# Memory's parts loaded early into B's buffers, key units ahead of the ssd projection, value units in halves

## The chip, the cores and the metric

The kernel runs on the 8 cores of one Trainium2 chip. Every core computes 64 of the 512 prompt tokens and one of the 8 sample tokens; no core sends anything to another. The metric is the device time of the slowest core, in microseconds (us).

## What is computed

One layer of a hybrid decoder, cut to what matters here:

```python
u = rmsnorm(h); z, xBC, dt, pool_in, gate_a, gate_b = split(u @ w_in)
act = silu(causal_conv4(xBC));  xs, B, C = split(act)          # 4 groups of 8 heads
y, state = ssd_scan(xs, softplus(dt), A, B, C) + d_skip * xs    # recurrence S = exp(dt A) S + dt x B^T
y = group_rmsnorm(y * silu(z)) @ w_ssd_proj                     # 2048 -> 1024
merged = sigmoid(gate_a) * y + sigmoid(gate_b) * pooled(pool_in)
x = x + merged @ w_o
k, v = mem @ w_xk, mem @ w_xv                                   # 256 memory tokens, 4 heads of 256
x = x + attention(rmsnorm(x) @ w_xq, k, v) @ w_xo               # sample rows use cached keys and values
x = x + relu(rmsnorm(x) @ w_up)**2 @ w_down
```

The keys and values of the memory, the states and the conv and pool edges are outputs too. All arithmetic is float32.

## The kernel before

**Units.** All weights come as 93 units of 128 x 2048 numbers (1 MB each), in one fixed order, from SyncE's DMA queue (line 456) into a ring of five raw buffers; the load of unit u waits until TensorE is done with unit u-5. Float32 precision is had from two parts: ScalarE rounds the unit to its high part (`split_hi`, line 388, into one of three `w_hi` buffers, so unit u waits for TensorE to be done with u-3), and VectorE subtracts to get the low part in place (`split_lo`, line 399). TensorE then makes three products, high by high, high by low and low by high. ScalarE and VectorE go two units ahead (AHEAD = 2): in their step u of the loops they split unit u+2, and other work of step u stands around it in a fixed order written out by hand.

**Order of the units.** 0 to 11 are B, C and x of the scan, convolved over all tokens (line 657). Then come z (12 to 19), pool_in (20 to 23), gate a (24 to 27), gate b (28 to 31), the pool weights pw (32, line 862), key units 0 to 2 (33 to 35, line 877), the ssd projection (36 to 43), key unit 3 (44), w_o (45 to 48), value units 0 and 1 (49, 50, line 892), w_xq (51 to 54), value units 2 and 3 (55, 56), w_xo (57 to 60), w_up (61 to 76) and w_down (77 to 92). Plain units run through `stream` (line 754), with the core's 66 token rows as the stationary operand and 512 columns per matmul.

**Own groups.** The scan's output of the core's own tokens is made group by group, between the units of z, pool_in and gate a: `own_weights(g)` after unit OWN_W[g] (TensorE line 783, ScalarE's exponential line 1114, VectorE lines 1432 and 1434, which release `mw_ready`), `own_outputs(g)` after the unit behind it (TensorE lines 793, 795, 799), and `own_finish(g)` on VectorE (lines 1442 to 1451) a step later. At the steps of STATE_AT the sample's state is scaled on ScalarE and updated and read on VectorE (`state_step`, lines 1459 and 1465); GpSimd loads and stores it (lines 501, 506). `pooled` (line 816) and `sample_y` (line 826) follow in gates a and b.

**Memory.** `mem_raw` and its two parts lie in the region of the conv and scan temporaries (r_t), so GpSimd may load it only when the four own groups are done (`y_ready`, `end_ready`, line 551). ScalarE makes the high part at its step U_YS + 1 (line 1153), ahead of the split of unit 33 in its order, and GpSimd the low part (line 556). The keys `k_t` and values `v_tok` lie in the region of B's channels and the first states (r_s), which also gives the last four raw buffers of the up projection (`more_raw`).

**Merge and attention.** VectorE multiplies gate a with the ssd projection and adds (lines 1545 and 1548, `m_ready`); TensorE turns the rows (`turn_rows`, line 917), runs two dummy matmuls (`keep_warm`, line 911), then w_o. `residual` (line 1562) adds x, the rows are turned and split (`residual_parts`, lines 1570 and 1575), then w_xq. GpSimd loads the cached keys and values (lines 573 and 574) once TensorE is done with w_o.

Of the kernel before, what the change touches and what calls it, by code (L numbers as in the profile page):

```python
# [169 lines left out]
def build(nc, a, o):  # L170
    with ExitStack() as ctx:
# [410 lines left out]
        def _(pe):  # L582
# [298 lines left out]
            def values(v):  # L881

                u = U_V[v]
                wait_parts(pe, u)
# [1 line left out]
                pe.wait_ge(pair_free[k_pair], freed)
                for j in range(2):
                    for k in range(KT):
                        hi, lo = (w[:, slot, k * 256:(k + 1) * 256] for w, slot in ((w_hi, u % HRING), (w_lo, u % RING)))
                        mh, ml = (m[:, k, j * P:(j + 1) * P] for m in (mem_hi, mem_lo))  # L890
                        for n, (m, w) in enumerate(((mh, hi), (mh, lo), (ml, hi))):
                            last = nc.tensor.matmul(pairs[k_pair][:, j, 0:XD], m, w, start=(k == 0 and n == 0),  # L892
                                                    stop=(k == KT - 1 and n == 2))
                last.then_inc(step_done, 1)
# [877 lines left out]
```

## Time and profile before

| | us |
|---|---|
| median of 3 runs | 534.42 (533.43 to 535.54) |
| the profiled execution, its own time | 535.33 |
| its span on the slowest core (3) | 533.4 |
| spans of the cores | 524.5 to 533.4 |
| TensorE busy | 487.3 (91%) |
| VectorE busy | 385.0 (72%) |
| ScalarE busy | 278.9 (52%) |
| GpSimd busy | 33.9 (6%) |
| read from and written to memory | 105.39 MB and 4.95 MB, 207 GB/s over the span |

The time of an execution is about 1.9 us more than the span of its slowest core. Times inside the kernel are counted from the start of the span.
### The profile page before, as it was taken

How to read it: one execution, taken by the hardware profiler on the slowest of the kernel's cores; microseconds unless marked ns; L12 is line 12 of the kernel's file. 1: busy time of each engine (PE TensorE's matmuls, PEld its weight loads, DVE VectorE, ACT ScalarE, POOL GpSimd, SP SyncE). 2: the span in 40 equal slices, each digit the busy share in tenths (PEclk: the TensorE clock that was granted, in tenths of full speed). 3: DMA queues.
4: the chain of work that ended last, by engine and by line, in shares of the span. 5: the costliest groups of instructions: out<-in, count | busy, mean ns of one | idle time of the engine just before them, and what ended most of it. 6: DMA issues, size and time to landing. Idle time of an engine off the chain costs nothing.

```text
span 533.4 us, 6906 instructions; the slowest of 8 cores (524.5 to 533.4 us)
## 1 busy us (share of the span) xinstructions
PE 487.3 (91%) x2856; PEld 361.9 (68%) x2856; DVE 385.0 (72%) x421; ACT 278.9 (52%) x321; POOL 33.9 (6%) x52
## 2 busy tenths in 40 slices
PE   6889799799999999879984899899799999999994
PEld 6889699798989765434553885659477555555552
DVE  0989728978585895987983767767551479999883
ACT  2945625534242575604574645565552468777661
POOL 0010000000000305220003000010000000000000
PEclk9789969999999999959998799999999999999998
DMA  7940602222222378767999249979967899999920
GB/s 196 326 163 10 228 0 83 81 80 80 79 80 80 113 245 252 236 158 203 235 307 319 92 181 301 342 255 312 352 217 229 273 333 340 351 346 345 347 116 20
DMA packets 17097, 110.78 MB, mean 208 GB/s; under 512 B 2050, under 2 KB 2322, under 8 KB 4650
## 3 DMA queue, kind: packets, MB, share of 16 engines
q1 hardware_dynamic: 14189, 99.91, 57.0%
q0 software_dynamic: 1792, 8.46, 4.8%
q10 hardware_dynamic: 1085, 1.97, 1.6%
q8 instruction: 22, 0.36, 0.3%
q14 instruction: 9, 0.07, 0.0%
HBM read 105.39 MB, written 4.95 MB: 207 GB/s over the span
## 4 chain that ended last, share of the span: by engine, by line
PE 68%; DVE 13%; DMA 9%; ACT 5%; issue 3%; POOL 0%; ACTq 0%; DVEq 0%; POOLq 0%
PE pair L754 30%; PE pair L657 15%; DVE w_lo L399 5%; PE pair L877 5%; DMA w_raw<-in_weights 4%; PE pair L892 3%; PE aux L684 3%; DMA mem_raw<-in_mem_t 3%; DVE hbuf L1330 2%; ACT w_hi L388 2%; DMA dtw<-in_w_dt 2%; PE pair L615 2%; PE aux L673 2%; PE pair L960 1%; PE aux L946 1%
## 5 line engine op out<-in xcount | busy, mean ns | idle before, releaser
L399 DVE TENSOR_TENSOR w_lo<-w_raw,w_hi 128x2048 fp32r<-128x2048 f32 x76 | 176.3, 2325 | 52.4 <-ACT w_hi L388 51.8
L388 ACT ACTIVATE w_hi<-w_raw 128x2048 fp32r<-128x2048 f32 x76 | 145.1, 1910 | 51.4 <-PE pair L754 26.0
L657 PE MATMUL pair<-u_hi,w_hi 128*128 128x258 f32 x288 | 61.0, 294 | 1.8 <-DVEq L1321 1.8
L657 PE MATMUL pair<-u_hi,w_lo 128*128 128x258 f32 x288 | 59.3, 288 | 0.0
L657 PE MATMUL pair<-u_lo,w_hi 128*128 128x258 f32 x288 | 59.2, 288 | 0.0
L657 PEld LDWEIGHTS pair<-u_hi,w_hi 128*128 128x128 f32 x288 | 45.8, 195 | 3.8 <-issue 3.5
L1330 DVE SCALAR_TENSOR_TENSOR hbuf<-cbuf,params,hbuf 128x512 f32<-128x512 f32 x60 | 44.9, 748 | 3.0 <-ACT hbuf L1033 0.9
L657 PEld LDWEIGHTS pair<-u_hi,w_lo 128*128 128x128 f32 x288 | 46.1, 195 | 0.0
L657 PEld LDWEIGHTS pair<-u_lo,w_hi 128*128 128x128 f32 x288 | 45.9, 195 | 0.0
L399 DVE TENSOR_TENSOR more_lo<-more_raw,w_hi 128x2048 fp32r<-128x2048 f32 x16 | 36.4, 2290 | 5.4 <-ACT w_hi L388 5.1
L754 PE MATMUL pair<-w_hi,act_hi 128*66 128x512 f32 x112 | 36.0, 403 | 3.0 <-DVE w_lo L399 3.0
L388 ACT ACTIVATE w_hi<-more_raw 128x2048 fp32r<-128x2048 f32 x16 | 30.7, 1916 | 10.6 <-PE pair L754 10.6
L754 PE MATMUL pair<-w_hi,act_lo 128*66 128x512 f32 x112 | 35.7, 401 | 0.0
L1039 ACT ACTIVATE tbuf<-hbuf 128x512 f32<-128x512 f32 (+1 forms) x24 | 13.7, 570 | 36.0 <-DVE hbuf L1330 36.0
L877 PE MATMUL pair<-mem_hi,w_hi 128*128 128x256 f32 x64 | 19.2, 301 | 10.9 <-DVE w_lo L399 10.9
L754 PE MATMUL pair<-w_hi,u_hi 128*66 128x512 f32 (+1 forms) x80 | 26.9, 418 | 0.0
L1318 DVE TENSOR_TENSOR cbuf<-pair,rstd_w 128x516 f32<-128x516 f32 x20 | 13.8, 691 | 17.2 <-PE pair L657 17.0
L754 PE MATMUL pair<-w_hi,u_lo 128*66 128x512 f32 (+1 forms) x80 | 25.8, 405 | 0.0
L754 PE MATMUL pair<-w_lo,u_hi 128*66 128x512 f32 (+1 forms) x80 | 25.8, 405 | 0.0
L754 PE MATMUL pair<-w_lo,act_hi 128*66 128x512 f32 x80 | 25.3, 398 | 0.0
L754 PEld LDWEIGHTS pair<-w_hi,act_hi 128*66 128x66 f32 x112 | 14.9, 138 | 14.8 <-DVE w_lo L399 3.1
L1032 ACT ACTIVATE edge<-cbuf 128x4 f32<-128x4 f32 x20 | 4.1, 204 | 38.3 <-DVE cbuf L1318 38.3
(309 smaller groups left out, 887.7 us busy)
## 6 DMA issues: line engine op xcount, KB each, us to landing
w_raw<-in_weights SPq DMA_DIRECT2D x76, 1024.0 KB, 8.8
more_raw<-in_weights SPq DMA_DIRECT2D x16, 1024.0 KB, 10.0
x_raw<-in_x_t SPq DMA_DIRECT2D x4, 516.0 KB, 12.4
w_raw<-in_weights SPq DMA_DIRECT2D x2, 512.0 KB, 11.5
s_state<-in_state POOLq DMA_DIRECT2D x4, 256.0 KB, 4.3
out_state_new<-s_state POOLq DMA_DIRECT2D x4, 256.0 KB, 7.8
out_state_end<-s_fin ACTq DMA_DIRECT2D x4, 256.0 KB, 8.9
mem_raw<-in_mem_t POOLq DMA_DIRECT2D x1, 1024.0 KB, 14.4
```

What stands on the lines that cost most here:

```text
L388: nc.scalar.activation(w_hi[:, u % HRING, :], raw_slots[slot_of(u)], ACT.Copy).then_inc(hi_ready, 1)
L399: eng.tensor_tensor(lo_slots[slot_of(u)], raw_slots[slot_of(u)], w_hi[:, u % HRING, :].bitcast(F32), ALU.subtract).then_inc(lo_p if u in L ...
L615: last = nc.tensor.matmul(pairs[k_pair][:, h, 0:HALF], w, x[:, k, h * HALF:(h + 1) * HALF], start=(k == 0 and n == 0), stop=(k == KT - 1 a ...
L657: last = nc.tensor.matmul(pairs[k_pair][:, h, 0:HALF], w, act[:, k, h * HALF:(h + 1) * HALF], start=(k == 0 and n == 0), stop=(k == KT - 1 ...
L673: nc.tensor.transpose(aux[0:m, t % 2, n * P:(n + 1) * P], src[:, c:c + m], ident)
L684: last = nc.tensor.matmul(aux[:, 3, :], b_tok[0:m, g, n, :], xdd[0:m, n, g * GW:(g + 1) * GW], start=(n == 0), stop=(n == 3))
L754: ins = nc.tensor.matmul(out, x[:, k, :], w[:, cols[h]], start=(first and i == 0 and n == 0), stop=(last_unit and i == 1 and n == 2))
L877: last = nc.tensor.matmul(pairs[k_pair][:, j, 0:MEM], w, m[:, k, :], start=(k == 0 and n == 0), stop=(k == KT - 1 and n == 2))
L892: last = nc.tensor.matmul(pairs[k_pair][:, j, 0:XD], m, w, start=(k == 0 and n == 0), stop=(k == KT - 1 and n == 2))
L1039: nc.scalar.activation(tbuf[t % 2][:, 0:n], hbuf[t % 2][:, 0:n], ACT.Tanh).then_inc(tanh_done, 1)
L1318: nc.vector.tensor_tensor(halves(cbuf[t % 2][:, TAPS - 1:TAPS - 1 + COLS]), pairs[k_pair][:, :, 0:HALF], halves(rstd_w[:]), ALU.mult).then ...
L1330: ins = nc.vector.scalar_tensor_tensor(out=h, in0=src[:, k:k + n], scalar=params[:, w:w + 1], in1=h, op0=ALU.mult, op1=ALU.add)
```

## The change

The memory's raw and low parts move to B's channels (r_s) and its high part to B's tokens; the keys and the cached values move to r_t. GpSimd issues the memory's load behind `own_prepare(2)`; ScalarE makes its high part at step 24 (MEM_AT) and VectorE, no longer GpSimd, its low part at step 25. The own groups go from units 17, 20, 22, 24 to 17, 20, 23, 26; the state steps from 18, 20, 26, 28 to 20, 23, 26, 29; `pooled` from 27 to 29 and `sample_y` from 29 to 31. Key unit 3 goes ahead of the ssd projection (units 33 to 36, ssd 37 to 44). Value unit 0 goes between ssd and w_o (45), value unit 1 behind w_o (50). Value units 0 to 2 are computed in halves, the first half ahead of `turn_rows` and the second behind it; the `keep_warm` behind the first turn is gone. GpSimd's loads of the cached keys and values wait for the first ssd unit instead of the last w_o unit, behind the wait for the merge that stands ahead of them in both. The loads of the up projection wait for the last value unit instead of the store of the keys. `residual` and the parts of x stand in new places of VectorE's and ScalarE's orders.

```diff
-U_SSD = U_PW + 4
+U_SSD = U_PW + 5
 U_O = U_SSD + 9
-U_Q = U_O + 6
+U_Q = U_O + 5
-U_K = (U_PW + 1, U_PW + 2, U_PW + 3, U_O - 1)
-U_V = (U_Q - 2, U_Q - 1, U_XO - 2, U_XO - 1)
-OWN_W = (U_Z + 5, U_Z + 8, U_Z + 10, U_Z + 12)
-STATE_AT = (U_Z + 6, U_Z + 8, U_Z + 14, U_Z + 16)
-U_POOLED, U_YS = U_GA + 3, U_GB + 1
+U_K = (U_PW + 1, U_PW + 2, U_PW + 3, U_PW + 4)
+U_V = (U_O - 1, U_Q - 1, U_XO - 2, U_XO - 1)
+OWN_W = (U_Z + 5, U_Z + 8, U_Z + 11, U_Z + 14)
+STATE_AT = (U_Z + 8, U_Z + 11, U_Z + 14, U_Z + 17)
+MEM_AT = U_Z + 12
+U_POOLED, U_YS = U_GB + 1, U_GB + 3
...
-        k_t = at("k_t", [P, KT, MEM], r_s)
+        mem_raw = at("mem_raw", [P, KT, MEM], r_s)
+        mem_lo = at("mem_lo", [P, KT, MEM], r_s, R32)
+        mem_hi = at("mem_hi", [P, KT, MEM], r_s + 24576, R32)
-        vs_tok = at("vs_tok", [P, 2, D], r_s + 24576)
-        mem_raw = at("mem_raw", [P, KT, MEM], r_t)
-        mem_lo = at("mem_lo", [P, KT, MEM], r_t, R32)
-        mem_hi = at("mem_hi", [P, KT, MEM], r_t + 8192, R32)
+        k_t = at("k_t", [P, KT, MEM], r_t)
+        vs_tok = at("vs_tok", [P, 2, D], r_t + 8192)
...
                 if u == U_UP + 1:
-                    sp.wait_ge(k_out, 16)
-                if u == U_UP + 2:
+                    sp.wait_ge(step_done, steps_to(U_V[3]))
+                if u == U_UP + 3:
                     sp.wait_ge(pv_mm, 1)
-                if u == U_UP + 3:
                     sp.wait_ge(v_out, 16)
... (GpSimd)
             own_prepare(2)
+            pool.dma_start(mem_raw[:], a["mem_t"]).then_inc(mem_in, 16)
             own_to_end(2)
             store_state(0)
             own_prepare(3)
+            own_to_end(3)
             store_state(1)
-            own_to_end(3)
...
-            pool.wait_ge(y_ready, GROUPS)
-            pool.wait_ge(end_ready, GROUPS)
-            pool.dma_start(mem_raw[:], a["mem_t"]).then_inc(mem_in, 16)
-            split_lo(nc.gpsimd, U_PW - 1)
-            pool.wait_ge(mem_hi_s, 1)
-            nc.gpsimd.tensor_tensor(mem_lo[:], mem_raw[:], mem_hi[:].bitcast(F32), ALU.subtract).then_inc(mem_lo_s, 1)
...
-            pool.wait_ge(step_done, steps_to(U_V[0] - 1))
+            pool.wait_ge(step_done, steps_to(U_SSD))
+            pool.wait_ge(y_ready, GROUPS)
             pool.dma_start(ks_t[:], a["keys_t"]).then_inc(cache_in, 16)
             pool.dma_start(vs_tok[:], a["values"]).then_inc(cache_in, 16)
... (TensorE)
             keys(0)
             keys(1)
+            keys(2)
             ... # turn of y
-            keys(2)
+            keys(3)
             job(U_SSD, (yt_hi, yt_lo), "ssd", units=8)
-            keys(3)
+            values(0, 0)
             pe.wait_ge(m_ready, 1)
             turn_rows(ga, 0, m_mm)
-            keep_warm(3, 2)
+            values(0, 1)
             job(U_O, act_parts[0], "o", halves_ready=(m_lo, 1))
-            values(0)
+            values(1, 0)
             pe.wait_ge(x_res, 1)
             turn_rows(x_own, 1, x_mm)
-            values(1)
+            values(1, 1)
             job(U_Q, act_parts[1], "q", halves_ready=(x_lo, 1))
-            values(2)
+            values(2, 0)
             pe.wait_ge(q_ready, 1)
             turn_rows(q_rows, 0, q_mm)
+            values(2, 1)
... (VectorE)
+                if u == MEM_AT + 1:
+                    dve.wait_ge(mem_hi_s, 1)
+                    nc.vector.tensor_tensor(mem_lo[:], mem_raw[:], mem_hi[:].bitcast(F32), ALU.subtract).then_inc(mem_lo_s, 1)
...
-            for u in range(U_O, U_V[0]):
+            for u in range(U_O, U_V[1]):
                 split_lo(nc.vector, u + AHEAD)
...
-            residual("o", U_V[0] - 1, 0)
-            split_lo(nc.vector, U_V[0] + AHEAD)
+            residual("o", U_V[1] - 1, 0)
+            split_lo(nc.vector, U_V[1] + AHEAD)
             residual_parts(0, C_GX)
-            split_lo(nc.vector, U_V[1] + AHEAD)
             row_norm(0)
```

## Rows read from the trace of the kernel before

**Rows 1.** Timeline of TensorE, 230 to 341 us: start, length, work, idle before
```profile
230.13 1.97 PE L793 MATMUL aux<-xdt,mw 64*64 64x64 f32 x16 [4.84 <-DVE mw L1434]
...
255.25 1.14 PE L793 MATMUL aux<-xdt,mw 64*64 64x64 f32 x16
...
258.38 0.68 PE L754 MATMUL pair<-w_hi,u_hi 128*66 128x512 f32 x2
...
273.43 3.65 PE L826 MATMUL aux<-consts,y_s 128*2 128x128 f32 x32 [1.48 <-POOL y_s L553]
...
282.60 0.28 PE L862 MATMUL pair<-w_hi,d_hi 128*66 128x256 f32 x1
295.74 0.58 PE L877 MATMUL pair<-mem_hi,w_hi 128*128 128x256 f32 x1 [10.16 <-DVE w_lo L399]
...
316.32 0.65 PE L754 MATMUL pair<-w_hi,yt_hi 128*66 128x512 f32 x2 [0.41 <-issue]
...
340.77 0.39 PE L877 MATMUL pair<-mem_hi,w_hi 128*128 128x256 f32 x1 [0.73 <-DVE w_lo L399]
```

**Rows 2.** Windows, slowest core: length, busy (x) per engine, clock, DMA share, GB/s
```profile
220.00:240.00 20.00, 15.16 (x50) 7.63 (x49) 18.33 (x30) 6.95 (x9) 4.22 (x6) 0.69 0.74 190
...
273.00:285.50 12.50, 12.07 (x80) 8.69 (x80) 7.07 (x4) 3.79 (x2) 0.34 (x2) 1.00 0.97 279
...
295.70:310.00 14.30, 14.26 (x113) 14.26 (x113) 7.89 (x5) 6.44 (x6) 0.55 (x1) 0.87 0.29 104
...
372.00:388.00 16.00, 12.95 (x50) 7.20 (x49) 8.39 (x6) 8.25 (x5) 0.00 (x0) 0.90 1.01 351
```

**Rows 3.** The chain that ended last, in order of time: start, length, what
```profile
251.39 1.00 PE aux L783 x2
...
272.57 14.45 DMA mem_raw<-in_mem_t
...
310.12 5.80 PE pair L877 x48
...
349.07 11.09 PE pair L754 x48
...
383.74 4.53 PE pair L754 x12
```

**Rows 4.** Timeline of VectorE, 214 to 229 us
```profile
214.29 1.13 DVE L1459 SCALAR_TENSOR_TENSOR s_state<-bc_s,xdt_s,s_state 128x128 f32<-128x128 f32 x4
...
217.16 2.28 DVE L399 TENSOR_TENSOR w_lo<-w_raw,w_hi 128x2048 fp32r<-128x2048 f32 x1
219.36 0.68 DVE L1442 TENSOR_TENSOR xdt<-xs_own,params 64x512 f32<-64x512 f32 x1
...
223.31 2.42 DVE L399 TENSOR_TENSOR w_lo<-w_raw,w_hi 128x2048 fp32r<-128x2048 f32 x1
...
226.78 1.13 DVE L1459 SCALAR_TENSOR_TENSOR s_state<-bc_s,xdt_s,s_state 128x128 f32<-128x128 f32 x4
...
228.79 0.68 DVE L1432 TENSOR_TENSOR xdt<-xs_own,dtk 64x512 f32<-64x512 f32 x1
```

**Rows 5.** Timeline of ScalarE, 329 to 380 us
```profile
329.42 1.92 ACT L388 ACTIVATE w_hi<-w_raw 128x2048 fp32r<-128x2048 f32 x1 [1.44 <-DMA w_raw<-in_weights]
...
339.60 1.91 ACT L388 ACTIVATE w_hi<-w_raw 128x2048 fp32r<-128x2048 f32 x1 [1.21 <-DMA w_raw<-in_weights]
...
373.82 1.92 ACT L388 ACTIVATE w_hi<-w_raw 128x2048 fp32r<-128x2048 f32 x1 [0.99 <-DMA w_raw<-in_weights]
379.45 1.91 ACT L388 ACTIVATE w_hi<-w_raw 128x2048 fp32r<-128x2048 f32 x1 [3.71 <-DMA w_raw<-in_weights]
```

**Rows 6.** Timeline of VectorE, 345 us, and of GpSimd, 349 and 360 us
```profile
345.00 1.22 DVE L1548 TENSOR_TENSOR ga<-ga,gb 66x1024 f32<-66x1024 f32 x1
...
349.28 0.53 POOL L570 DMA_DIRECT2D row_gain<-in_norm_final  x1
360.46 0.58 POOL L573 DMA_DIRECT2D ks_t<-in_keys_t  x1 [10.64 <-PE pair L754]
```

More of the change, by code:

```diff
@@ L145, in lo_count @@
     return pool, sum((v in LO_POOL) == pool for v in range(u + 1))
-PAIR_USES = ([f"t{t}" for t in range(T_B, T_C)] + ["c"] + [f"t{t}" for t in range(T_X, TILES)] + ["z0", "z1", "pu", "ga", "gb", "pw", "k0", "k1", "k2", "ssd", "k3", "o", "v0", "v1",
+PAIR_USES = ([f"t{t}" for t in range(T_B, T_C)] + ["c"] + [f"t{t}" for t in range(T_X, TILES)] + ["z0", "z1", "pu", "ga", "gb", "pw", "k0", "k1", "k2", "k3", "ssd", "v0", "o", "v1",
                                                "q", "v2", "v3", "pv", "xo", "up0", "up1", "up2", "up3", "down"])
@@ L559, in _ @@
             pool.dma_start(o["pool_rows"], pu[:]).then_inc(pu_out, 16)
+            store_state(3)
+            pool.wait_ge(st_read, GROUPS)
+            nc.gpsimd.tensor_tensor(y_s[:, :, 0], y_s[:, :, 0], tmp_s[:, 0:XT], ALU.add).then_inc(ys_ready, 1)
             pool.wait_ge(pool_mm, 1)
@@ L879, in keys, with values @@
                 last.then_inc(step_done, 1)
-            def values(v):
+            def values(v, j):
                 u = U_V[v]
-                wait_parts(pe, u)
                 k_pair, freed = pair_of(f"v{v}")
[L886 to L894, printed above, removed]
+                if j == 0:
+                    wait_parts(pe, u)
+                    pe.wait_ge(pair_free[k_pair], freed)
+                for k in range(KT):
+                    hi, lo = (w[:, slot, k * 256:(k + 1) * 256] for w, slot in ((w_hi, u % HRING), (w_lo, u % RING)))
+                    mh, ml = (m[:, k, j * P:(j + 1) * P] for m in (mem_hi, mem_lo))
+                    for n, (m, w) in enumerate(((mh, hi), (mh, lo), (ml, hi))):
+                        last = nc.tensor.matmul(pairs[k_pair][:, j, 0:XD], m, w, start=(k == 0 and n == 0),
+                                                stop=(k == KT - 1 and n == 2))
+                if j == 1:
+                    last.then_inc(step_done, 1)
             keys(0)
             keys(1)
+            keys(2)
             pe.wait_ge(yn_ready, 1)
@@ L948, in _ @@
             last.then_inc(sc_mm, 1)
-            values(3)
+            values(3, 0)
+            values(3, 1)
             pe.wait_ge(sc_exp, 1)
@@ L1102, in gate, with keys_out, values_out @@
                 nc.scalar.activation(rows(dst), both(k_pair), ACT.Tanh, scale=stats[0:R, ST_INVH:ST_INVH + 1]).then_inc(signal, 1)
+            def keys_out(v):
+                k_pair, _ = pair_of(f"k{v}")
+                act.wait_ge(step_done, steps_to(U_K[v]))
+                nc.scalar.activation(k_t[:, 2 * v:2 * v + 2, :], pairs[k_pair][:, :, 0:MEM], ACT.Copy).then_inc(pair_free[k_pair], 1)
+            def values_out(v):
+                k_pair, _ = pair_of(f"v{v}")
+                act.wait_ge(step_done, steps_to(U_V[v]))
+                nc.scalar.activation(v_tok[:, :, v * XD:(v + 1) * XD], pairs[k_pair][:, :, 0:XD], ACT.Copy).then_inc(pair_free[k_pair], 1)
             act.dma_start(x_own[:], a["x_own"]).then_inc(own_in, 16)
[L1105 removed]
+            for u in range(U_Z, U_SSD):
+                if u - 1 in U_K:
+                    keys_out(U_K.index(u - 1))
                 n = u - U_Z
@@ L1148, in _ @@
                     nc.scalar.activation(eight(d_hi[:]), turned_bank(1), ACT.Copy).then_inc(pool_hi, 1)
+                if u == MEM_AT:
+                    act.wait_ge(mem_in, 16)
+                    nc.scalar.activation(mem_hi[:], mem_raw[:], ACT.Copy).then_inc(mem_hi_s, 1)
+                if u == U_PW:
+                    gate(gb[:], "gb", U_PW - 1, gb_ready)
+                    act.wait_ge(gb_ready, 1)
+                    act.sem_inc(pair_free[pair_of("gb")[0]], 1)
                 if u == U_YS + 1:
@@ L1189, in _ @@
                 nc.scalar.activation(four(act_parts[0][0], b), turned_four(0, b), ACT.Copy, scale=0.5).then_inc(m_hi, 1)
-            keys_out(3)
-            act.wait_ge(pair_free[pair_of("k3")[0]], pair_of("k3")[1] + 1)
-            act.sem_inc(k_ready, 1)
-            for u in range(U_O, U_V[1]):
+            values_out(0)
+            for u in range(U_O, U_V[1] + 1):
                 split_hi(act, u + AHEAD)
@@ L1479, in minus @@
                 nc.vector.tensor_tensor(eight(lo), bank, eight(hi).bitcast(F32), ALU.subtract).then_inc(signal, 1)
-            for u in range(U_Z, U_PW + 1):
+            for u in range(U_Z, U_SSD):
                 n = u - U_Z
@@ L1487, in _ @@
                     own_weights(g)
-                if u == U_PW:
+                if u == U_K[3]:
+                    dve.wait_ge(yt_mm, 1)
+                    for b in range(4):
+                        last = nc.vector.tensor_tensor(y_t[:, 4 * b:4 * b + 4, :], aux[:, b, 0:4 * R].rearrange("p (k r) -> p k r", r=R),
+                                                       params[:, C_SSD + 4 * b:C_SSD + 4 * b + 4].unsqueeze(2).to_broadcast([P, 4, R]), ALU.mult)
+                    last.then_inc(yt_t, 1)
+                if u == U_PW + 1:
                     k_pair, _ = pair_of("pw")
@@ L1700, in weight_units @@
         by_row(w_in[:, 0:D_INNER]), by_row(w_in[:, OFF_POOL:OFF_GA]), by_row(w_in[:, OFF_GA:OFF_GB]), by_row(w_in[:, OFF_GB:]),
-        pool_w, keys[0:3], by_row(w["w_ssd_proj"][0]), keys[3:4], by_row(w["w_o"][0]), values[0:2],
+        pool_w, keys, by_row(w["w_ssd_proj"][0]), values[0:1], by_row(w["w_o"][0]), values[1:2],
         by_row(w["w_xq"][0]), values[2:4], by_row(w["w_xo"][0]), by_row(w["w_up"][0]), by_row(w["w_down"][0])])
```

47 lines of the change are left out of this document (11 added, 36 removed).

## Prediction, made before the changed kernel was run

> **What bounds the kernel now.** The page says TensorE is busy for 91% of the span, so the first question is where it stands still, and the second where it runs at 1.2 GHz instead of 2.4. I read TensorE's timeline for its idle brackets, then the windows for the clock, then the timelines of the engines that release it. Between z and w_xq there are three costs. At 225.3 TensorE stands 4.84 us for `mw` of own group 1 [rows 1], and the granted clock of 220 to 240 us is 0.69, which is (1 - 0.69) x 20 / 0.5 = 12.4 us at the lower level [rows 2]. At 285.6 it stands 10.16 us for the first key unit [rows 1]. The releaser named is the split of unit 33, but that split stands in ScalarE's order behind `mem_hi`, and that waits for the memory's load, which the chain of waits shows for 14.45 us from 272.57 on [rows 3]; it may only start when the own groups are done. The clock of the next window is 0.87, 3.7 us at the lower level [rows 2], a loss of 1.9. In w_xq TensorE is busy for 12.95 of 16 us with clock 0.90 [rows 2]: 3.05 us idle and 3.2 us at the lower level, a loss of 1.6. From w_up on it never waits, so the earlier weight loads there are worth nothing.
>
> **The own groups.** VectorE sets the pace here. Prices from its timeline, start to start: a split 2.2, `own_finish` 3.95 (219.36 to 223.31), `state_step` 2.0 (226.78 to 228.79) to 2.87 (214.29 to 217.16), `own_weights` 1.3 (228.79 to TensorE's 230.13) [rows 1, 4]. On TensorE: a plain unit 11.09 / 4 = 2.77, a key unit 5.8, `own_weights` 1.0 [rows 3], `own_outputs` 258.38 - 255.25 = 3.1 [rows 1]. The first state step leaves the place ahead of `mw` 1, and takes the place of the second, so `mw` 1 is ready 2.87 earlier, at 227.3; the wait from 225.3 shrinks to 2.0. From there VectorE has, up to `mw` 3: six splits (units 23 to 28) 13.2, two `own_finish` 7.9, two state steps 4.0, two `own_weights` 2.6, the memory's low part 2.2 (a split's shape, new here), and about 1.0 of waiting for ScalarE, which now has the memory's high part: 30.9, so `mw` 3 at 258.2. Its `mw` 2 comes at 227.3 + 4.4 + 3.95 + 2.2 + 2.0 + 1.3 = 241.2. TensorE is ready for that at 227.3 + 3.1 + 3 x 2.77 + 1.0 = 239.7 and waits 1.5; it is ready for group 3 at 241.2 + 3.1 + 3 x 2.77 + 1.0 = 253.6 and waits 4.6. So "spread" does not free TensorE: VectorE's list, one split longer and with all four state steps behind `mw` 0, is the bound. From the outputs of group 3 to pw there were 282.60 - 255.25 = 27.35 us with six units and 1.8 of waits, 1.48 of them for `y_s` [rows 1]; now four units and no wait: 27.35 - 5.5 - 1.8 = 20.0, pw at 278.2.
>
> The clock decides what this is worth. The 4.84 us wait left TensorE slow for some 10 us of work, a loss of about 5.5. The 4.6 us wait should do the same; as less work stands behind it I take 4 (0 to 5.5). The 2.0 us wait may cost nothing, or what the idle time in w_xq cost, 1.6: I take 0.8. So pw starts at 283.0 against 282.60 before: the own section gives nothing. The bounds are 278.2 and, with a second long slow stretch, 287.
>
> **The memory.** Its load is issued near 211 and needed at ScalarE's step 24, near 240. It took 14.45 us beside other loads [rows 3], so even twice that is hidden. Its high part costs ScalarE 1.9 and its low part is counted above. Splits 33 to 35 are then ready before the key units. Key unit 0 starts 3.0 behind pw, at 286.0, not 295.74. Four key units are 23.2 and the turn of y 1.0, with 0.4 of issue: ssd starts at 310.6, against 316.32 with three key units done. The chain for the turn (`y_all`, squares, root, scale) is some 13 us and lies beside three key units, 17.4. This is the gain: 10.2 of wait and 1.9 of clock.
>
> **ssd and the merge.** The loads set the pace here: ScalarE's splits come (339.60 - 329.42) / 3 = 3.4 us apart, each released by a load [rows 5], against 2.77 on TensorE. Ring and order are the same, so the 24.45 us from 316.32 to 340.77 [rows 1] stay: value unit 0 starts at 335.0. The merge was ready at 346.22 [rows 6], 29.9 behind ssd's start; VectorE does it behind the split of one more unit, which is late by the same loads, so 340.5 now. Half a value unit ends at 337.9, and TensorE waits 2.6. This wait is new: a whole key unit, 5.8, used to cover the merge. The turn is 0.6, the second half 2.9 (it replaces the dummy matmuls, and hides the parts of the merge): w_o starts at 344.1 and ends at 355.2. The new wait's clock costs 0 to 1.6, I take 0.8: 356.0.
>
> The Trainium skill, HBM Reference, "Specifications (TRN2)", gives each core of a busy pair about 358 GB/s, 2.9 us for a unit. By it ssd would be nearly paced by TensorE and this wait 0.5 shorter; the rows' 3.4 are slower than that, and the sum goes by the rows.
>
> **w_o to w_xq.** GpSimd issued the cached keys 11.2 us behind the load of the final gain [rows 6], because it waited for w_o. Now nothing holds it, and 2 MB come inside w_o, not behind it. Beside them weight units came 379.45 - 373.82 = 5.6 apart instead of 3.4 [rows 5]. `residual` now stands behind the split of unit 51, and the parts of x behind that of unit 52; before it was one unit less each. Unit 50's load starts at the end of value unit 0 (344.9), is split on ScalarE from 352 and on VectorE by 356.1: value unit 1 has its first half by 359. Unit 51 is split from 357.6 to 361.8, `residual` is 1.2: ready at 363.0, a wait of 4.0. The turn and second half end at 366.4. Unit 52 is split from 363.2 to 367.4, the parts take 1.5: w_xq starts at 368.9, a wait of 2.5. With 11.1 for four units and 1.2 for the clock behind the longest wait (0 to 4), w_xq ends at 381.2. Before it ended at 383.74 + 4.53 = 388.27 [rows 3]. These waits are where over half of the gain goes. If the cached values' load should be spread so that 51 and 52 come 3.4 apart, they shrink by some 4; if each takes 7.5 they grow by 4.
>
> **The rest.** In value unit 2 the turn of q now lies inside it, and ScalarE copies its result ahead of its part of the turned q: the scores start 0.6 later than they would. The first loads of w_up go earlier past the stores of keys and values; they are due 15 us later, cost 0. GpSimd's stores of states are one group later; the last waits for nothing on the path.
>
> **The sum.** 388.27 - 381.2 - 0.6 = 6.5 us from 535.33, 528.8. But core 3 was the slowest by 3.5 us, and its loss of 1.6 in w_xq was its own bad luck, as the clock of w_xq says; the slowest core of the changed kernel will be another, so I give these 1.6 back: 530.4. Against the median of 534.42 that is 0.75% faster. A difference of under 0.5% (531.7 to 537.1) can hardly be told from none.
>
> **Rivals.**
> A. *Forecast*, 527 to 532: chance 0.45.
> B. *The clock stays up at the new waits.* The short ones are below 3 us, as the 1.48 us wait for `y_s`, with no clock lost in its window [rows 2]. Then 4 + 0.8 + 0.8 + 1.2 = 6.8 are not paid: 523.6. Against it speaks the 4.84 us wait, so like the one of group 3. Chance 0.15.
> C. *The loads eat the gain.* The cached keys and values in w_o slow units 51 and 52 to 7.5 us each: +4, 534.4. For it: DMA at share 1.01 in w_xq [rows 2]. Against: the same 2 MB fell on two value units before, and the forecast has them at 5.6 already. Chance 0.22.
> D. *Slower: TensorE's clock.* There are six new waits of 1.5 to 4.6 us. If the ones of 2.0 and 2.6 us each bring the 12 us of lower level that the 4.84 us wait brought, group 1 costs 5.5 instead of 0.8, the merge likewise, and the parts of x 3 more: +12.4, 542.8. It decides from 6.7 us more than forecast. The Trainium skill, TensorE: Matmul & The Clock Gate, "HAM oscillation — how this bites in real kernels", says a wait between bursts makes TensorE start each next burst cold; the 0.69 after the 4.84 us wait agrees, the 1.48 us wait does not. Chance 0.15.
> E. *The change does not do what it says*, the memory's parts still come late: then the 12 us stay and the waits come on top, 542. The load has 29 us. Chance 0.03.
>
> **How the numbers follow.** Below 531.7 lie nine tenths of A and all of B: 0.56. Within 0.5%: a tenth of A and C: 0.27. Slower: D and E, 0.17 after rounding. The range takes A, B, C and the near part of D: 523.5 to 538.5. The predicted time is 530.4.
>
> **What would show it.** Right: no idle bracket at the first key unit, ssd starting near 311; a bracket of 4 to 5 us at `own_outputs` 3 and a clock under 1 behind it; pw near 283; brackets of about 2.6 at the turn of `ga` and 4 at that of `x_own`, released by VectorE; w_xq ending near 381. Wrong: VectorE idle in the own section (then pw comes before 280), the cached keys landing without stretching unit 51, or a clock at the lower level through w_o.

## The result and the profile after

The changed kernel took 536.66 us (median of 8 runs, 536.22 to 537.91) beside 533.70 us (532.55 to 535.54) for the kernel before on the same chip: a ratio of 1.0045, with a 95% interval of 1.0025 to 1.0064. I had forecast 530.4 and a gain of 0.75%; it is a small loss instead. The profiled run took 536.4 us, its slowest core (7) spans 534.5. In some executions the cores of one die run at a lower granted clock and the time is some per cent longer; the ratios in this document compare only executions without that, the medians take all.

Timeline of TensorE in the changed kernel, 230 to 396 us (start, length, work, idle before and what ended it). The lines answer to [rows 1]; L789 is the first matmul group of `own_outputs`, L858 pw, L873 the key units, L888 the value units, L915 a turn, L945 the scores.

```profile
230.22 1.97 PE L789 MATMUL aux<-xdt,mw 64*64 64x64 f32 x16 [4.36 <-DVE mw L1433]
249.05 1.14 PE L789 MATMUL aux<-xdt,mw 64*64 64x64 f32 x16 [0.82 <-DVE mw L1433]
266.54 1.97 PE L789 MATMUL aux<-xdt,mw 64*64 64x64 f32 x16 [4.69 <-DVE mw L1433]
...
290.41 0.33 PE L858 MATMUL pair<-w_hi,d_hi 128*66 128x256 f32 x1
...
293.28 0.28 PE L873 MATMUL pair<-mem_hi,w_hi 128*128 128x256 f32 x1
...
317.34 0.62 PE L750 MATMUL pair<-w_hi,yt_hi 128*66 128x512 f32 x2
...
341.44 0.39 PE L888 MATMUL pair<-w_hi,mem_hi 128*128 128x256 f32 x1 [0.35 <-DVE w_lo L400]
...
346.82 0.82 PE L915 MATMUL aux<-consts,ga 66*128 66x66 f32 x8 [2.25 <-DVE ga L1548]
...
368.52 0.58 PE L888 MATMUL pair<-w_hi,mem_hi 128*128 128x256 f32 x1 [5.47 <-DVE w_lo L400]
...
373.80 0.99 PE L915 MATMUL aux<-consts,x_own 66*128 66x66 f32 x8
...
396.18 0.62 PE L945 MATMUL aux<-k_t,qt_p 128*66 128x256 f32 x2 [1.08 <-issue]
```

Windows of the same core (length, busy per engine, granted clock, DMA share, GB/s), for [rows 2]:

```profile
220.00:240.00 20.00, 15.64 (x53) 7.90 (x52) 18.46 (x28) 7.52 (x9) 2.88 (x3) 0.70 0.57 198
240.00:260.00 20.00, 19.18 (x81) 9.83 (x80) 14.98 (x24) 13.94 (x17) 2.65 (x4) 0.96 0.80 245
260.00:280.00 20.00, 15.31 (x58) 8.13 (x57) 15.87 (x25) 7.75 (x9) 1.15 (x2) 0.74 0.54 188
280.00:310.00 30.00, 30.00 (x232) 26.50 (x232) 23.17 (x24) 19.72 (x21) 3.28 (x3) 1.00 0.81 259
```

The change does what it says: the 10.16 us wait at the first key unit is gone, and from 280 to 310 us TensorE is busy all the time at 2.4 GHz. What it gave is spent in three other places. First, pw starts at 290.41, not 282.60 as before and not 283.0 as forecast: 7.4 us over the forecast. Second, 2.25 us at the turn of `ga`. Third, 5.47 us at value unit 1. The scores start at 396.18.

The two units behind `own_outputs` 1, from the chain that ended last (start, length, what):

```profile
236.09 8.21 PE pair L750 x24
```

The timelines of VectorE, GpSimd (POOL) and ScalarE (ACT) in the own section, in this order:

```profile
217.35 1.53 DVE L1441 TENSOR_TENSOR xdt<-xs_own,params 64x512 f32<-64x512 f32 x1
...
227.07 1.67 DVE L1464 SCALAR_TENSOR_TENSOR s_outer<-s_state,bc_s 128x128 f32<-128x128 f32 x1
...
228.68 0.28 DVE L1464 SCALAR_TENSOR_TENSOR s_outer<-s_state,bc_s 128x128 f32<-128x128 f32 x1
...
243.48 2.29 DVE L400 TENSOR_TENSOR w_lo<-w_raw,w_hi 128x2048 fp32r<-128x2048 f32 x1 [4.81 <-ACT w_hi L389]
```

```profile
216.32 2.01 POOL L520 TENSOR_TENSOR xend<-xs_own,own_end 64x512 f32<-64x512 f32 x1 [4.41 <-PE aux L795]
...
227.53 1.05 POOL L513 TENSOR_TENSOR seg_rhs<-consts,dtk 64x512 f32<-64x512 f32 x1
```

```profile
241.53 1.92 ACT L389 ACTIVATE w_hi<-w_raw 128x2048 fp32r<-128x2048 f32 x1 [13.66 <-PE pair L750]
```

Two VectorE instructions that take 0.68 and 0.28 elsewhere take 1.53 and 1.67 while GpSimd works beside them. These two lengths are 2.2 of the 2.9 us by which `mw` 1 is later than forecast, 230.2 instead of 227.3; the rest was there before, as the unit behind the outputs of group 0 already starts 0.6 us later than in the kernel before (216.15, not 215.59). TensorE waits 4.36 us. After it the outputs take 5.87 us (230.22 to 236.09) instead of 3.1, and two units 8.21 instead of 5.55: TensorE is at 1.2 GHz, for (1 - 0.70) x 20 / 0.5 = 12 us of that window. VectorE then stands 4.81 us for ScalarE, which itself stood 13.66 us for TensorE up to 241.53, because it may write the next `w_hi` only when TensorE is done with an older one.

The chain around value unit 1:

```profile
347.64 4.33 PE pair L888 x24
...
351.98 12.22 DMA w_raw<-in_weights
...
366.17 2.30 DVE w_lo L400
```

Unit 50's buffer comes free at the end of value unit 0, near 352. Its load takes 12.22 us, beside the 2 MB of cached keys and values that GpSimd had issued at 350.15 and 350.71.

### The profile page after: what moved, and what is told of

The parts are those of the page before. It is cut to its first block, busy times and chain, and to the rows that moved or that the text cites. A ratio compares the mean times of both kernels' runs of the same rounds, so it can differ in the third digit from the quotient of the medians.

```text
span 534.5 us, 6899 instructions; the slowest of 8 cores (523.2 to 534.5 us)
## 1 busy us (share of the span) xinstructions
PE 490.2 (92%) x2852; PEld 365.3 (68%) x2852; DVE 386.0 (72%) x422; ACT 279.3 (52%) x321; POOL 31.7 (6%) x51
## 3 DMA queue, kind: packets, MB, share of 16 engines
q10 hardware_dynamic: 1085, 1.97, 1.1%
## 4 chain that ended last, share of the span: by engine, by line
PE 69%; DVE 17%; DMA 6%; ACT 6%; issue 2%; ACTq 0%; DVEq 0%
PE pair L750 31%; PE pair L653 12%; DVE w_lo L400 5%; PE pair L888 5%; PE pair L873 4%; DMA w_raw<-in_weights 4%; DVE hbuf L1329 4%; PE aux L680 3%; ACT w_hi L389 2%; PE pair L611 2%; DMA dtw<-in_w_dt 2%; PE aux L669 2%; PE pair L960 1%; PE aux L945 1%; ACT hbuf L1033 1%
## 5 line engine op out<-in xcount | busy, mean ns | idle before, releaser
L400 DVE TENSOR_TENSOR w_lo<-w_raw,w_hi 128x2048 fp32r<-128x2048 f32 x76 | 173.6, 2289 | 60.3 <-ACT w_hi L389 59.6
L888 PE MATMUL pair<-w_hi,mem_hi 128*128 128x256 f32 x64 | 20.6, 321 | 5.8 <-DVE w_lo L400 5.8
L750 PEld LDWEIGHTS pair<-w_hi,act_lo 128*66 128x66 f32 x112 | 15.3, 136 | 10.6
```

Of the source, the lines that this page charges most:

```text
L400: eng.tensor_tensor(lo_slots[slot_of(u)], raw_slots[slot_of(u)], w_hi[:, u % HRING, :].bitcast(F32), ALU.subtract).then_inc(lo_p if u in L ...
L750: ins = nc.tensor.matmul(out, x[:, k, :], w[:, cols[h]], start=(first and i == 0 and n == 0), stop=(last_unit and i == 1 and n == 2))
```

## The experiments

The kernels were measured in three groups, 1 to 4, 5 to 8 and 9 to 12, each together with the kernel before; each ratio is to the kernel before of its own group. Where no core is named, rows and times are those of the slowest core of the profiled run.

**1. The own groups' distances as before.**

```diff
-OWN_W = (U_Z + 5, U_Z + 8, U_Z + 11, U_Z + 14)
-STATE_AT = (U_Z + 8, U_Z + 11, U_Z + 14, U_Z + 17)
+OWN_W = (U_Z + 5, U_Z + 8, U_Z + 10, U_Z + 12)
+STATE_AT = (U_Z + 6, U_Z + 8, U_Z + 14, U_Z + 16)
```

> The changed kernel with the own groups and state steps back at their old units (17, 20, 22, 24 and 18, 20, 26, 28); pooled and sample_y stay at 29 and 31, all else stays changed. Theory 1 (the spread own groups are what costs: VectorE's list behind them makes TensorE wait 4.7 us for group 3, and the slow clock behind it makes it dearer): no wait for mw of group 3, no second stretch at 1.2 GHz, pw starts near 284 instead of 290.4, and the whole is 6 to 7 us faster than the changed kernel, 530, that is 0.993 of the kernel before. Rival (the own section is bound by VectorE in any order, and the memory's low part there is what costs): pw stays near 289, time near 535.5, ratio 1.003.

Measured: 534.93 us, 1.0008 (0.9974 to 1.0043). The time is the rival's, but only two cores make it so. On six of the eight the theory holds: group 3 does not wait, and pw starts between 278.80 and 283.33. On cores 4 and 5 (5 is the slowest) group 3 waits 3.32 and 4.00 us and pw starts at 287.45 and 289.44. VectorE's timeline on core 5 names a cause that neither theory had:

```profile
256.22 0.69 DVE L1448 TENSOR_TENSOR s_fin<-s,own_dec 128x512 f32<-128x512 f32 x1 [4.37 <-DMA out_state_end<-s_fin]
```

The store of the previous group's `s_fin` had not landed: the longest one took 14.1 us from issue to landing there and 13.4 on core 4, and at most 11.4 on the other cores. In experiment 6, which has the old order of state loads and stores as well, no core has this wait; that the order is the reason is likely but not shown.

**2. The cached keys and values later**, at the end of w_o (GpSimd waits for the unit before value unit 1).

> The changed kernel, but GpSimd loads the cached keys and values only when TensorE is done with w_o (unit 49), as the kernel before did. Theory 1 (these 2 MB hold up the load of unit 50, and that is TensorE's 5.5 us wait ahead of value unit 1, with a slow clock behind it): the wait falls under 1 us, w_xq starts 5 to 7 us earlier, but 1 to 3 us come back as waits in w_xq, where the loads now fall; 533 us, ratio 0.998. Rival (unit 50 is late because its load starts only when value unit 0 is done, and the 2 MB only change which unit is late): the wait stays above 3 us and the time at 536, ratio 1.004.

Measured: 535.65 us, 1.0029 (1.0002 to 1.0055), nearer to the rival. The trace has a part of each: the wait at value unit 1 is gone, as the theory said, and one of 3.56 us stands at value unit 2:

```profile
386.14 0.58 PE L888 MATMUL pair<-w_hi,mem_hi 128*128 128x256 f32 x1 [3.56 <-DVE w_lo L400]
```

The 2 MB delay whichever unit is being loaded beside them.

**3. The memory's part alone**: the kernel before with the memory's parts in their new buffers, loaded early, its high part at unit z + 12 and its low part on VectorE; own groups, order of units and whole value units as before. The keys, the cached values and the waits of the first loads of w_up change with it, as they share these buffers.

> The kernel before with one part of the change: the memory's load issued behind own_prepare(2), its parts in B's buffers, the high part at step 24 of ScalarE and the low part at step 25 of VectorE, keys and cached values in the other region. Order of the units, own groups, value units and the time of the cached loads are those of before. Theory 1 (the wait at the first key unit and its slow clock are all that was to be had, and the other parts give it away): the wait of 10.2 us is gone, pw starts up to 2 us later for VectorE's extra 2.2 us, 10 to 11 us faster than before: 523.5, ratio 0.981. Rival (what waited at the first key unit waits later, for loads in the ssd projection and w_xq that come at an unchanged rate): 529, ratio 0.991.

Measured: 523.59 us (523.31 to 526.20, 4 runs), 0.9805 (0.9749 to 0.9862), as reckoned. TensorE, with the scores at L944:

```profile
231.34 1.96 PE L791 MATMUL aux<-xdt,mw 64*64 64x64 f32 x16 [4.83 <-DVE mw L1433]
...
285.84 0.28 PE L860 MATMUL pair<-w_hi,d_hi 128*66 128x256 f32 x1
...
373.45 0.68 PE L752 MATMUL pair<-w_hi,act_hi 128*66 128x512 f32 x2 [2.08 <-DVE w_lo L400]
...
383.27 0.62 PE L944 MATMUL aux<-k_t,qt_p 128*66 128x256 f32 x2 [0.59 <-DVE qt_s L428]
```

The scores start 12.9 us earlier than in the changed kernel: 4.6 of that is there at pw, and 8.3 comes between pw and the scores. So one of the three parts of the change has the whole gain, and the other two together cost more than it.

**4. Four dummy matmuls ahead of the waits for `mw` 1 and 3**, in the changed kernel.

```diff
+                if g in (1, 3):
+                    keep_warm(3, 4)
                 pe.wait_ge(mw_ready, g + 1)
```

> The changed kernel with four dummy matmuls (128 x 512, some 3.6 us) put into TensorE's waits for mw of own groups 1 and 3, behind the wait for the bank they write; nothing else moves, the waits for mw end when they did. Theory 1 (about half of the loss of the own section is the clock, not the waits): the granted clock stays at 2.4 GHz behind both waits, own_outputs take 3.1 instead of 5.9 us, pw starts 8 to 9 us earlier, near 281; 528 us, ratio 0.989. Rival (VectorE's list is the bound and a faster TensorE only waits longer for it): pw starts at 288 or later, 535 us.

Its four runs lie between 529.66 and 544.58 us and give no ratio, so what it shows is its profile. The clock does not fall behind group 1, but on seven cores it falls one group later, behind a wait of 1.88 to 1.94 us for `mw` 2. These are windows of the slowest core, 6:

```profile
220.00:240.00 20.00, 19.07 (x77) 9.55 (x76) 19.83 (x28) 10.43 (x15) 3.63 (x3) 1.00 0.72 244
240.00:260.00 20.00, 18.12 (x63) 8.71 (x62) 17.56 (x27) 10.82 (x12) 2.27 (x4) 0.74 0.65 203
```

and these the own group 1 and pw of core 3:

```profile
226.95 1.14 PE L796 MATMUL aux<-xdt,mw 64*64 64x64 f32 x16 [0.93 <-DVE mw L1435]
...
277.85 0.33 PE L865 MATMUL pair<-w_hi,d_hi 128*66 128x256 f32 x1
```

With one such stretch instead of two, pw starts at 285.12 on core 6, between the theory's 281 and the rival's 288. Core 3 has none (its granted clock is 1.00 in every window from 220 to 310 us) and takes 50.9 us from group 1 to pw.

**5. The cached keys and values at 288 us**, beside the key units, in the changed kernel:

```diff
             pool.dma_start(row_gain[:], a["pool_scale"].to_broadcast([R, D])).then_inc(gain_in, 16)
+            pool.wait_ge(y_ready, GROUPS)
+            pool.wait_ge(end_ready, GROUPS)
+            pool.wait_ge(fin_out, 16 * GROUPS)
+            pool.dma_start(ks_t[:], a["keys_t"]).then_inc(cache_in, 16)
+            pool.dma_start(vs_tok[:], a["values"]).then_inc(cache_in, 16)
...
-            pool.wait_ge(step_done, steps_to(U_SSD))
-            pool.wait_ge(y_ready, GROUPS)
-            pool.dma_start(ks_t[:], a["keys_t"]).then_inc(cache_in, 16)
-            pool.dma_start(vs_tok[:], a["values"]).then_inc(cache_in, 16)
```

> The changed kernel with one edit: the cached keys and values are loaded when the last state of the own groups is stored (near 290 us, beside the key units, where the queue of weight loads has pauses), not behind the merge (350 us). Theory (the 2 MB stretch unit 50's load, 355.5 to 363.0, and so make the 5.47 us wait at value unit 1): that wait falls under 1, its 6.8 us at 1.2 GHz go too, no wait takes its place at value unit 2, the scores come 6 to 8 us earlier: 529.5 us, 0.992 of the kernel before. Rival (the ring: unit 50's buffer is free only at the end of value unit 0, near 352, and the load is too late even alone): a wait of 3 or more stays at value unit 1 or comes at value unit 2, 534.5 us, 1.001.

Measured: 530.21 us, 0.9945 (0.9924 to 0.9966). The wait at value unit 1 is gone, none takes its place at value unit 2, and one of 1.16 us stands at the turn of `x_own`:

```profile
369.20 0.72 PE L916 MATMUL aux<-consts,x_own 66*128 66x66 f32 x8 [1.16 <-DVE x_own L1563]
...
392.12 0.62 PE L946 MATMUL aux<-k_t,qt_p 128*66 128x256 f32 x2 [1.08 <-issue]
```

DMA issues between 345 and 375 us (count, KB each, median us to landing), in the changed kernel and then in this one:

```profile
w_raw<-in_weights SPq DMA_DIRECT2D x5, 1024.0 KB, 12.5
```

```profile
w_raw<-in_weights SPq DMA_DIRECT2D x6, 1024.0 KB, 7.2
```

The theory holds: the buffer of unit 50 comes free late, but not too late; what made it late is the 2 MB beside it.

**6. The whole own section as before** (distances, places of the pooled and sample work, GpSimd's order), the rest as changed.

> The changed kernel with the whole own section as before: distances of own groups and states, the places of the pooled and sample work, and GpSimd's order of state loads and stores. The order of key, ssd and value units and the halves stay changed. Theory (spreading the own groups costs 4.6 us, the order of units 8.3): no wait at own group 3, pw at 286, key unit 0 at 289 without a wait, waits of 2.2 at the merge and 5.4 at value unit 1 stay: 532 us, 0.9965 of before. Rival (the section needs its spread once the memory's parts are in it): a wait of 4 at own group 3 as in the run with only the distances undone, 535 us, 1.002.

Measured: 539.37 us, 1.0121 (1.0095 to 1.0147). Both missed. Group 3 does not wait and pw starts at 286.27, as the theory said, but key unit 0 does wait, for the gate of `gb`, which the changed ScalarE list has behind the squares of y:

```profile
294.13 0.55 PE L873 MATMUL pair<-mem_hi,w_hi 128*128 128x256 f32 x1 [4.89 <-ACTq L1167]
```

**7. GpSimd's order.** In the changed kernel:

```diff
             pool.dma_start(mem_raw[:], a["mem_t"]).then_inc(mem_in, 16)
-            own_to_end(2)
-            store_state(0)
             own_prepare(3)
+            store_state(0)
+            pool.wait_ge(mw_ready, 2)
+            own_to_end(2)
             own_to_end(3)
             store_state(1)
```

> The changed kernel with GpSimd's order alone altered: own_prepare 3 ahead of the store of state 0, and both own_to_end 2 and 3 only when mw 1 is ready, so that GpSimd does nothing beside own_finish 0 and state step 0. Theory (VectorE's long instructions there, xdt 1.53 instead of 0.67 and s_outer 1.67 instead of 0.28, come from GpSimd working beside them): both fall to their short durations, the wait for mw 1 falls from 4.4 to 2.0 to 2.5. If TensorE's clock then stays up, units 22 and 23 take 5.6 instead of 8.2, VectorE no longer waits for them, pw comes at 284 and the time is 530.5 us (0.994 of before); if it falls all the same, pw comes at 288.2 and the time is 534.5 (1.001). Rival (the collisions are not the cause): the wait stays 4.4, 536.5 us (1.0045).

Measured: 534.09 us, 1.0006 (0.9988 to 1.0023), with the wait at 2.13 us: the theory, by its branch in which the clock falls. The `xdt` of the first `own_finish` is back at 0.68 and every `s_outer` at 0.29. GpSimd pays instead, where it now works beside two splits of VectorE (its other `xend`, of the same shape, takes 1.22), and the `xdt` behind these splits is now the long one:

```profile
227.19 5.21 POOL L520 TENSOR_TENSOR xend<-xs_own,own_end 64x512 f32<-64x512 f32 x1 [1.36 <-DVE mw L1434]
232.63 1.22 POOL L520 TENSOR_TENSOR xend<-xs_own,own_end 64x512 f32<-64x512 f32 x1 [0.23 <-PE aux L796]
```

```profile
231.43 1.52 DVE L1442 TENSOR_TENSOR xdt<-xs_own,params 64x512 f32<-64x512 f32 x1
```

The Trainium skill, SBUF — State Buffer, "SBUF: two separate sides", says that VectorE and GpSimd share one pair of ports, and that a GpSimd instruction, or a VectorE instruction with two inputs in SBUF beside a GpSimd one that reads SBUF, holds that pair for its whole length while the other engine is blocked. The durations agree, both ways round: the 5.21 us `xend` ends 0.9 us behind the second split (231.50), and the 1.52 us `xdt` half a microsecond behind that `xend` (232.40). The recorded starts do not always say who came first: in the changed kernel the `s_outer` of 1.67 us starts at 227.07 and `seg_rhs` at 227.53.

This run also prices the clock, for its cores differ. On core 3, the slowest, group 1 starts at 227.15 and pw at 286.89, 59.7 us, and group 3 waits long:

```profile
262.97 1.97 PE L790 MATMUL aux<-xdt,mw 64*64 64x64 f32 x16 [4.62 <-DVE mw L1434]
```

Core 7 has the same instructions and the same wait at group 1:

```profile
226.39 1.14 PE L790 MATMUL aux<-xdt,mw 64*64 64x64 f32 x16 [2.13 <-DVE mw L1434]
241.16 1.14 PE L790 MATMUL aux<-xdt,mw 64*64 64x64 f32 x16 [1.94 <-DVE mw L1434]
258.02 1.14 PE L790 MATMUL aux<-xdt,mw 64*64 64x64 f32 x16 [0.91 <-DVE mw L1434]
...
277.73 0.33 PE L859 MATMUL pair<-w_hi,d_hi 128*66 128x256 f32 x1
```

It takes 51.3 us from group 1 to pw, 8.4 less. The windows differ in the clock, core 3's first:

```profile
220.00:240.00 20.00, 17.87 (x61) 9.19 (x60) 16.35 (x26) 8.69 (x11) 8.51 (x4) 0.74 0.56 191
240.00:260.00 20.00, 17.54 (x76) 8.39 (x74) 18.46 (x27) 13.69 (x16) 1.90 (x4) 1.00 0.92 264
260.00:280.00 20.00, 17.03 (x71) 9.87 (x72) 15.86 (x35) 8.29 (x9) 2.01 (x4) 0.74 0.64 230
```

```profile
220.00:240.00 20.00, 17.09 (x74) 8.64 (x72) 19.83 (x38) 12.56 (x16) 9.51 (x6) 1.00 0.79 252
240.00:260.00 20.00, 17.93 (x76) 8.85 (x76) 19.16 (x27) 11.37 (x11) 2.27 (x5) 0.83 0.98 253
260.00:280.00 20.00, 20.00 (x118) 13.47 (x118) 18.09 (x26) 12.65 (x12) 3.28 (x3) 1.00 0.90 279
```

Core 3 is slow twice, behind group 1 and behind the 4.62 us wait at group 3. Core 7 is slow once, behind the 1.94 us wait at group 2 (6.8 us of its second window). Up to `mw` 3 core 3 loses 4.2 us to core 7 (35.8 for 31.6), since its VectorE waits 3.51 and 1.40 us for ScalarE, core 7's 0.28 and 0.42; from there to pw it loses the other 4.2 (23.9 for 19.7). Core 7's own slow stretch costs nothing on this path: VectorE's list goes on, and TensorE only waits less at group 3, 0.91 us. Six cores went core 3's way; core 4 went core 7's, behind a wait of 1.97 us.

**8. Memory alone, with dummies and early cached loads**: the kernel of experiment 3, four dummy matmuls ahead of the wait for `mw` 1 only, the cached loads as in 5.

> The kernel before with the memory's early parts alone (523.6 us, 0.9805), and two more edits: four dummy matmuls ahead of the wait for mw 1, and the cached keys and values loaded near 290 us. The dummies' results are used by nothing. Theory: the 10 us at 1.2 GHz behind the 4.8 us wait go (some 4 us), and the 2.1 us wait in w_xq goes: 518 us, 0.971 of before. Rival (the clock falls at a later wait instead, as in the run with dummies where it fell near 245 us on most cores, and the loads set the pace anyway): 523 us, 0.980.

Measured: 519.12 us (three runs from 518.65 to 519.57, a fourth of 560.98), 0.9726 (0.9703 to 0.9749), the theory, and the fastest kernel of the study. The scores start at 379.52, and w_xq has no wait left. The dummies shorten the wait for `mw` 1 to 1.40 us; on six cores the clock holds behind it, on cores 4 and 5, the slowest, it falls (0.83 from 220 to 240 us).

**9. As 6, with the gate of `gb` ahead of the squares of y again**, as in the kernel before.

> The run with the whole own section undone, and the gate of b on ScalarE back ahead of the squares of y as in the kernel before (in that run it stood behind them, and key unit 0 waited 4.89 us for it). Theory (own section 4 to 5 us, order of the later units 8.3): key unit 0 at 289 to 290, wait under 1, waits of 2.3 at the merge and 5.5 at value unit 1 stay: 532.5 us, 0.997 of before. Rival (key unit 0 waits for another thing of ScalarE's list, because the squares of y come ahead of the key units' copies): 536 us, 1.004.

Measured: 541.40 us, 1.0099 (1.0063 to 1.0134). Both missed. Key unit 0 does not wait, key unit 1 does; only the rival's kind of cause is right, with VectorE in ScalarE's place:

```profile
300.16 0.55 PE L873 MATMUL pair<-mem_hi,w_hi 128*128 128x256 f32 x1 [4.71 <-DVE gb L1497]
```

**10. As 5, with value unit 0 whole ahead of the turn of `ga`.**

```diff
             values(0, 0)
+            values(0, 1)
             pe.wait_ge(m_ready, 1)
             turn_rows(ga, 0, m_mm)
-            values(0, 1)
+            keep_warm(3, 2)
```

> The changed kernel with the cached keys and values loaded near 290 us (530.2 us, 0.9945) and value unit 0 whole ahead of the turn of the merged rows, with two dummy matmuls behind the turn as before. Theory (half a unit is too short a cover for the merge): the wait of 2.3 to 2.7 us there goes and its 3.4 us at 1.2 GHz, 1.9 us of dummies come: 528 us, 0.990. Rival (the loads set the pace, so the wait comes back at value unit 1 or 2): 530 us, 0.994.

Measured: 528.58 us, 0.9860 (0.9824 to 0.9897), the theory. The turn comes with no wait, and the scores start at 388.22 instead of 392.12. A half is too short a cover for the merge; here a whole unit is enough.

**11. The changed kernel mended**: 5, 7 and 10 together, and 2, 2 and 1 dummy matmuls ahead of the waits for `mw` 1, 2 and 3.

> The changed kernel with four edits: cached loads near 290 us, value unit 0 whole, GpSimd's order as in its run, and dummy matmuls (2, 2, 1) ahead of the waits for mw 1, 2 and 3. Theory (in the own section nothing is lost but by the clock: on two cores of the run with GpSimd's order it stayed up, and pw began at 277.7 against 286.9 on the slowest core): no stretch at 1.2 GHz before 300 us on most cores, pw at 278 to 279, 519 us, 0.973 of before. Rival (the clock falls behind a later wait in the section, as in the run with four dummies at two waits): pw at 284, 524 us, 0.982.

Measured: 523.35 us, 0.9769 (0.9742 to 0.9796). The time is the rival's, the ratio lies between the two forecasts, and the trace is the rival's. The first two waits are covered (0.41 and 0.25), the third is not (2.69), and on seven cores the clock falls there; pw starts at 283.58. The turn of `ga` waits 1.29 us although value unit 0 is whole, so a whole unit is not always enough.

```profile
259.43 1.96 PE L797 MATMUL aux<-xdt,mw 64*64 64x64 f32 x16 [2.69 <-DVE mw L1437]
```

**12. Experiment 8 with the cached loads late as before.**

> The kernel before with the memory's early parts (0.9805) and four dummy matmuls ahead of the wait for mw 1, the cached keys and values loaded late as before. It separates the two edits of the run that gave 519.1 us. Theory (both count: the clock in the own section some 2 to 3 us, the wait in w_xq 2): 521 us, 0.977. Rival (the loads set the pace up to w_xq, so time gained in the own section is waited for there): 523 us, 0.980.

Measured: 523.56 us, 0.9773 (0.9743 to 0.9804). The time is the rival's and the ratio the theory's, with both ratios in the interval; the trace decides for the rival. Beside experiment 3 pw is 2.4 us earlier (283.40), but w_xq waits 2.27 for its weights and the scores start at 382.65, 0.6 earlier. What the dummies gain is waited for at the loads, until those are mended too (experiment 8). The intervals of 8 and 12 just touch, so the share of each edit is known roughly.

## Why the prediction was wrong

**The step that failed** is the wait at own group 1 and its clock: "The 2.0 us wait may cost nothing, or what the idle time in w_xq cost, 1.6: I take 0.8." Two terms of it were mis-sized.

- The wait was 4.36. The list behind `mw` 1 was right but its prices were not: `own_finish` took 4.8 (217.35 to 222.15) and not 3.95, the state step 3.4 (225.48 to 228.89) and not 2.0. I had 2.0 to 2.87 for a state step from [rows 4], took the lower, and never asked why the same eight instructions differ. The kernel before answers it, in the timelines of VectorE and GpSimd inside the step of 2.87:

```profile
215.89 1.12 DVE L1465 SCALAR_TENSOR_TENSOR s_outer<-s_state,bc_s 128x128 f32<-128x128 f32 x1
```

```profile
215.74 1.13 POOL L519 TENSOR_TENSOR xend<-xs_own,own_end 64x512 f32<-64x512 f32 x1 [4.93 <-PE aux L799]
```

  The change moves the state step away from this `xend` and puts `own_finish` beside it, and a state step beside `seg_rhs`. Experiment 7 moves GpSimd away and has 2.13.
- The clock cost 5.4 at once (2.8 in the outputs, 2.6 in two units), not 0.8. A 2.1 us wait did not spare it: on core 3 of experiment 7 the stretch from group 1 to the next `own_weights` took 13.5 us, on core 7, whose clock stayed up there, 8.8. None of my rows had a wait of about 2 us. The 0.8 was the middle between nothing and the 1.6 of w_xq, and no row showed it.

**A coupling was missing.** I had `mw` 3 at 258.2, as VectorE's list with 1.0 us of waiting. It came at 266.5: 2.9 from `mw` 1, and the rest because VectorE waited 4.81 and 1.40 for ScalarE, the longer time because ScalarE stood for TensorE's slow units. I took VectorE as the bound and TensorE's clock as a cost beside it, to be added once; through the three buffers of `w_hi` the slow clock delays the engine that sets the pace. With the clock up the plain sum was good: it had 50.9 us from `mw` 1 to pw (227.3 to 278.2), and core 3 of experiment 4, which has no slow stretch, takes 50.9.

**What held.** The wait at group 3, 4.69 for 4.6, and its clock: 23.9 us from its outputs to pw, for 24.0. Key unit 0 without a wait 3 us behind pw. ssd in 24.1 us to value unit 0, for 24.4, bound by the loads. The merge's wait, 2.25 for 2.6. Shifted by the 7.4 us at pw, w_xq should have ended at 388.6, and ended at 388.65. The forecast is 6.3 us short of the result, and the 7.4 us at pw are more than all of it. What hides the rest is the 1.6 us that I gave back at the end for core 3's bad luck: no run shows that term. Without it the sum is 528.8, and 7.4 more is 536.2, where the profiled run took 536.4.

**Right in sum, wrong in place.** From value unit 1 to w_xq I had waits of 4.0 and 2.5, and 1.2 for the clock: 7.7. Measured were 5.47 ahead of value unit 1 and 2.4 of clock in its first half (5.28 instead of 2.9): 7.9. That the sums agree is luck. I let the cached loads slow units 51 and 52; they were split 3.3 and 2.5 us behind one another, and unit 50, loaded while the 2 MB moved, took all of it. The wait at value unit 1 is also 2.57 to 6.14 us over the eight cores. That the cached loads could run where the queue has pauses (the DMA share is 0.81 in the window 280 to 310) I did not ask; experiment 5 gets 1.0% from it, in the difference of the two ratios.

**The rivals.** D named the mechanism: the clock falls behind a new short wait. It was priced right for group 1 and too high elsewhere: the merge's wait cost 1.5 of clock, not 5.5, and the parts of x did not wait. B, no clock lost at any of the waits, happened on no core of the changed kernel or of experiment 7; the two best cores there kept the clock behind group 1 and lost it behind group 2. C had the right cause, the 2 MB, at the wrong unit: not 51 and 52 but 50. E did not happen.

**What stays open.** What the spread of the own groups costs in the end. Up to pw it can be read: from group 1 to pw the eight cores of the changed kernel take 57.8 to 60.2 us, those of experiment 6 54.0 to 54.9, and the six of experiment 1 without the wait for `s_fin` 53.3 to 54.3, so the spread costs some 4 to 6 us there. But experiments 1, 6 and 9, which undid it, each brought another wait on the slowest core (`s_fin`, `gb` on ScalarE, `gb` on VectorE), so no run shows the time without it. Why the store of `s_fin` lands late on two cores of experiment 1 was not settled.

## What to carry to other kernels

Price an instruction at the place where it will stand: what the engine that shares a port with it does there, and what its DMA will run beside. A short wait of TensorE in front of a stage that is paced by another engine costs more than its length, when the slow clock comes back through the buffers to the engine that sets the pace, and nothing when it does not, as on core 7 of experiment 7; a few dummy matmuls in the wait are cheap, but they pay only once the next bound, here the loads, is moved too. And of a change with several parts, run each alone: here the memory's part was worth 2% by itself, and the other two gave back more than that. Look at every core, too: in experiment 1 six of the eight said one thing and the slowest another.

## What the hardware did that I had not expected

VectorE and GpSimd lengthen each other's instructions by whole instructions: 0.68 becomes 1.53 and 0.28 becomes 1.67 on VectorE, 1.22 becomes 5.21 on GpSimd. Behind waits of one length, 2.13 us, TensorE's clock fell to 1.2 GHz on six cores of one run and stayed at 2.4 on two, where it fell only behind the next wait, of 1.94 and 1.97 us; from group 1 to pw cores 3 and 7 then differ by 8.4 us. In experiment 8 it fell on two cores behind a wait of 1.40 us, and on core 7 of experiment 11 it stayed up behind one of 2.71. The Trainium skill, TensorE: Matmul & The Clock Gate, "HAM oscillation — how this bites in real kernels", has a matmul kernel in which waits for loads, longer than these, make TensorE start every next burst cold. The six cores agree with it at 2.13 us, the two do not.
